# 34 instead of 14 of 38 projection pairs by seven half-size products, with part of the low parts on GpSimd

### Which function is being tuned?

```python
def first_block(x, ...):
    ...
    h2 = rmsnorm(x, g_mlp_norm[l])
    u = jax.nn.relu(jnp.einsum('bsd,df->bsf', h2, w_ff_up[l]))      # 1024 -> 4096
    x = x + jnp.einsum('bsf,fd->bsd', u * u, w_ff_down[l])
    return x

def second_block(x, ...):
    ...
    gate, up = _split_cols(rmsnorm_2(x, norm_ffn[l]) @ w_gate_up[l], (D_FF_2, D_FF_2))   # 1024 -> 2 x 2816
    x = x + (jax.nn.silu(gate) * up) @ w_down[l]
    return rmsnorm_2(x, norm_final)
```

### What does the change do?

The strings `SEVEN` say, for each group, which pairs go by seven products: 6 of 16 in the first block become 14, and 4 of 11 gate and up pairs in the second block become 10 each, so 14 of 38 become 34. The turned activations are made beside the first three tiles of each feed-forward part, and their low parts move from VectorE to GpSimd. The table `LOWS` names the products of a seven-product pair whose `wlo` GpSimd makes: 3 of 7 for the pairs of the first block (`up`), 5 of 7 for the gate pairs (`swish`) and 3 of 7 for the up pairs (`times`) of the second. Work left behind at the end of a group is placed earlier in the down projection (`cap=1`).

```diff
-SEVEN = "----" "7-7-" "7-7-" "7-7-", "--7-" "7-7-" "7--"
+SEVEN = "--77" "7777" "7777" "7777", "-777" "7777" "777"
+TURNED = {(0, 1): [("sv_q", 0)], (0, 2): [("sv_t", 0), ("sv_q", 1)], (1, 0): [("sv_t", 1), ("sv_q", 2)],
+          (2, 0): [("sv_t", 2), ("sv_q", 3)], (2, 2): [("sv_t", 3)]}
+LOWS = {"up": (1, 3, 5), "swish": (0, 2, 3, 5, 6), "times": (1, 3, 5)}
...
+    def turned(self, ph, n, g):
+
+        for at in range(3):
+            yield from islice(g, 1)
+            for kind, j in TURNED.get((n, at), ()):
+                yield [st(kind, (ph, j))]
+
-    def after_seven(self, g, hold=False):
-
-        left, self.left7, n, steps = self.left7, [], 0, list(g)
+    def after_seven(self, g, hold=False, cap=3):
+
+        left, self.left7, n, steps = [(min(at, cap), y) for at, y in self.left7], [], 0, list(g)
...
                 order.append(("feed", (len(ops), self.lo_engine)))
+                if i in LOWS[p.ev]:
+                    self.pool_lows.add(len(ops))
                 p.ops[i] = len(ops)
...
+        for n, (kind, what) in enumerate(order):
+            if kind == "feed" and what[0] + 2 in self.pool_lows:
+                order[n] = kind, (what[0], "pool")
         return order
...
-    def seven_turned_lo(ph, j):          # vector_program
...
-            dve.wait_ge(*at("sv_th", (ph, j, n)))
...
+    def seven_turned_lo(ph, j):          # pool_program
+        t = k.seven[ph == "ffn"]
+        q = t["t"]
+        for n in range(4):
+            pool.wait_ge(*at("sv_th", (ph, j, n)))
+            tt(t["tl"][:, 4 * n + j, :], q[n], t["th"][:, 4 * n + j, :].bitcast(F32), ALU.subtract).then_inc(*up("sv_tl", (ph, j, n)))
```

More of the change, by code:

```diff
@@ L138 @@
 SAME = {"act_small": "gs_bcol gs_g gs_ea gs_ercol gs_bgcol gs_scol gs_row ff_row sp_e sp_ln sv_p0 sv_p1 sv_p2 sv_th up_sq",
-        "dve_small": "gs_be gs_neg gs_sp gs_al gs_bl gs_er gs_bg gs_sc sp_abs ff_b ff_lf eps cx0 sv_sum sv_d sv_q sv_tl sv_11 sv_12 sv_21 sv_22",
-        "pe_small": "pe_frow pe_gcol pe_grow", "pe_s": "mp_z xa_s", "pe_pt": "mp_tr pe_xt", "pe_pv": "mp_o pe_xo",
+        "dve_small": "gs_be gs_neg gs_sp gs_al gs_bl gs_er gs_bg gs_sc sp_abs ff_b ff_lf eps cx0 sv_sum sv_d sv_q sv_11 sv_12 sv_21 sv_22",
+        "pool_small": "sv_tl", "pe_small": "pe_frow pe_gcol pe_grow", "pe_s": "mp_z xa_s", "pe_pt": "mp_tr pe_xt", "pe_pv": "mp_o pe_xo",
         "sm_mx": "mp_mx xa_mx", "sm_nm": "mp_nm xa_nm", "sm_rc": "mp_rc xa_rc", "sm_n": "mp_n xa_n",
@@ L454, in __init__ @@
         self.lo_engine = "dve"
-        self.nseven, self.left7, self.last7 = 0, [], {}
+        self.nseven, self.left7, self.last7, self.pool_lows = 0, [], {}, set()
     def paced(self, key, work, *chains):
@@ L845, in ff1 @@
                               [("dve_ev", (name, col, 0))], b=k.f1t[t % 4], t=t, free=free)
-                if c == 0:
-                    yield from islice(g, 1)
-                    yield [st("sv_q", ("mlp", m // 2)) if m % 2 == 0 else st("sv_t", ("mlp", m // 2))]
+                if c == 0 and m < 3:
+                    yield from self.turned("mlp", m, g)
                 yield from self.after_seven(g, m % 2 and SEVEN[0][4 * c + (m + 1) // 2:][:m < 7] == "7")
             yield from self.after_seven(self.residual("w_ff_down", "u1", range(8 * c, 8 * c + 8), "mix2" if c == 3 else None, "norm_mix_2",
-                                                      ("w_ff_up", 4096 - 128, 0)))
+                                                      ("w_ff_up", 4096 - 128, 0)), cap=1)
         yield [st("fence", "gdn")]
@@ L1107, in ff2 @@
                 for n, g in enumerate((gate, times)):
[L1108 to L1112, removed]
+                    if c == 0 and 2 * m + n < 3:
+                        yield from self.turned("ffn", 2 * m + n, g)
                     yield from self.after_seven(g, n and m % 2 and m < nt - 1 and SEVEN[1][4 * c + (m + 1) // 2] == "7")
@@ L1115, in ff2 @@
                 yield [st("tables", None)]
-            yield from self.after_seven(self.residual("w_down_2", "u2", range(8 * c, 8 * c + nt), "fin" if c == 2 else None, None, None))
+            yield from self.after_seven(self.residual("w_down_2", "u2", range(8 * c, 8 * c + nt), "fin" if c == 2 else None, None, None), cap=1)
         halves = [self.gemm("w_down_2", 896, range(16, 22), "u2", "half", None, [("dve_ev", ("w_down_2", 896, 16, c0))], n=T // 2,
@@ L2382, in seven_turned @@
         stt(q[3], x21, g2, q[1], ALU.mult, ALU.subtract).then_inc(*up("sv_q", (ph, j, 3)))
-    def seven_turned_lo(ph, j):
-        t = k.seven[ph == "ffn"]
-        q = t["t"]
-        for n in range(4):
-            dve.wait_ge(*at("sv_th", (ph, j, n)))
-            tt(t["tl"][:, 4 * n + j, :], q[n], t["th"][:, 4 * n + j, :].bitcast(F32), ALU.subtract).then_inc(*up("sv_tl", (ph, j, n)))
     def seven_post(p, i):
@@ L2765, in vector_program @@
             seven_turned(*a)
-        elif kind == "sv_t":
-            seven_turned_lo(*a)
         elif kind == "sv_mm":
@@ L2963, in pool_program @@
             sub(*a)
+        elif kind == "sv_t":
+            seven_turned_lo(*a)
         elif kind in ("sv_ev", "sv_mul") and (kind, a[0].ev) in (("sv_ev", "up"), ("sv_mul", "times")):
```

### Where does the old version spend its time?

One profiled execution on the slowest core, in us unless ns is written; L12 is line 12 of the kernel. 1 busy time (PEld: TensorE's weight loads), 2 busy tenths in 40 slices (PEclk: granted clock), 3 DMA queues, 4 the chain that ended last, 5 costly groups with the idle time before them and its releaser, 6 DMA issues.

```text
span 2163.6 us, 33576 instructions
## 1 busy us (share of the span) xinstructions
PE 2145.8 (99%) x12460; PEld 1765.8 (82%) x12460; DVE 1256.1 (58%) x2298; ACT 1038.3 (48%) x1950; POOL 469.9 (22%) x372
## 2 busy tenths in 40 slices
PE   9999999999999999999999999999999999999998
PEld 7777778888888888878787887777788888888887
DVE  5535664445845546666767335665556458757464
ACT  6655653333534435456657433544435445434244
POOL 2443220001201102354555550000110001101001
PEclk9999999999999999999999999999999999999999
DMA  5223212333333323322222224222234322323332
GB/s 183 79 83 96 67 54 83 97 98 98 94 97 102 100 86 108 99 74 81 62 84 65 64 83 137 84 84 78 77 93 129 112 69 93 103 88 108 97 104 92
DMA packets 107218, 199.31 MB, mean 92 GB/s; under 512 B 11800, under 2 KB 13976, under 8 KB 106800
## 3 DMA queue, kind: packets, MB, share of 16 engines
q1 hardware_dynamic: 107056, 197.16, 29.3%
HBM read 194.97 MB, written 2.15 MB: 91 GB/s over the span
## 4 chain that ended last, share of the span: by engine, by line
PE 97%; DVE 1%; ACT 1%; DMA 1%; issue 0%; SPq 0%; DVEq 0%; ACTq 0%
PE bank L1258 25%; PE bank L1264 24%; PE bank L1260 24%; PE bank L1210 20%; PE bank L1213 3%; PE bank L1279 1%; PE bank L1282 1%; PE bank L1284 1%; DMA stage<-in_wall 0%; DMA x<-in_xT 0%; DVE fout L2277 0%; DVE acc L2277 0%; SPq L2988 0%; ACT sqb L1828 0%; ACT whi L1788 0%
## 5 line engine op out<-in xcount | busy, mean ns | idle before, releaser
L1788 ACT ACTIVATE whi<-stage 128x512 fp32r<-128x512 f32 x668 | 412.9, 625 | 383.9 <-PE bank L1264 331.1
L1258 PE MATMUL bank<-hh,whi 128*128 128x512 f32 x1456 | 585.9, 402 | 0.4 <-ACT bv L1879 0.3
L1264 PE MATMUL bank<-hh,wlo 128*128 128x512 f32 x1456 | 568.7, 391 | 0.4 <-DVE wlo L2277 0.4
L1260 PE MATMUL bank<-hl,whi 128*128 128x512 f32 x1456 | 568.1, 390 | 0.4 <-DVE hl L2280 0.3
L2277 DVE TENSOR_TENSOR wlo<-stage,whi 128x512 fp32r<-128x512 f32 x492 | 378.0, 787 | 63.9 <-ACT whi L1788 59.3
L1264 PEld LDWEIGHTS bank<-hh,wlo 128*128 128x128 f32 x1456 | 273.3, 188 | 60.1 <-DVE wlo L2277 1.5
L1258 PEld LDWEIGHTS bank<-hh,whi 128*128 128x128 f32 x1456 | 273.7, 188 | 58.1 <-issue 3.7
L1260 PEld LDWEIGHTS bank<-hl,whi 128*128 128x128 f32 x1456 | 274.0, 188 | 54.6 <-DVE hl L2280 1.7
L2867 POOL TENSOR_TENSOR wlo<-stage,whi 128x512 fp32r<-128x512 f32 x176 | 239.7, 1371 | 310.1 <-ACT whi L1788 309.7
L2277 DVE TENSOR_TENSOR x<-bank,x 128x512 f32<-128x512 f32 (+1 forms) x81 | 55.5, 685 | 170.3 <-PE bank L1264 170.2
L2867 POOL TENSOR_TENSOR acc<-acc,sqb 128x512 f32<-128x512 f32 x34 | 45.7, 1345 | 278.5 <-ACT sqb L1801 278.5
(11 more groups left out here) (448 smaller groups left out, 3987.3 us busy)
## 6 DMA issues: line engine op xcount, KB each, us to landing
stage<-in_wall SPq DMA_DIRECT2D x682, 256.0 KB, 2.7
gbc<-rows SPq DMA_DIRECT2D x8, 512.0 KB, 3.9
band<-in_toep SPq DMA_DIRECT2D x16, 256.0 KB, 3.5
x<-in_xT SPq DMA_DIRECT2D x8, 256.0 KB, 5.5
fb<-rowsf SPq DMA_DIRECT2D x8, 256.0 KB, 3.7
out_y<-fout SPq DMA_DIRECT2D x8, 256.0 KB, 2.6
memx<-in_memT SPq DMA_DIRECT2D x1, 1024.0 KB, 9.2
memx<-in_mem2T SPq DMA_DIRECT2D x1, 1024.0 KB, 4.8
```

The lines of the kernel that those rows point to most:

```text
L1258: pe.matmul(o, wh, hi, start=j == 0, stop=False)
L1260: pe.matmul(o, wh, lo, start=False, stop=False)
L1264: i = pe.matmul(o, wl, hi, start=False, stop=end)
L1788: act.activation(k.whi[u % NSPLIT][:], k.source(u), ACT.Copy).then_inc(*up("whi", u))
```

### How fast was the old version?

| | |
|---|---|
| median of 3 runs | 2165.33 us (2163.25 to 2165.59) |
| span of the profiled execution | 2163.6 us |
| TensorE matmul busy | 2145.8 us (99%) |
| VectorE busy | 1256.1 us (58%) |
| ScalarE busy | 1038.3 us (48%) |
| GpSimd busy | 469.9 us (22%) |
| share of TensorE in the chain that ended last | 97% |

### What was predicted before the run?

TensorE bounds both feed-forward parts, but VectorE's and GpSimd's shared SBUF time would exceed its time. Second-part losses of 2 to 5, 7 to 10 and 2 to 5 us, less a first-part gain of 1 to 3, gave 2178 us, range 2152 to 2194.

### What happened to the run time?

The kernel now needs 4.3% more time.

The changed kernel takes 2257.64 us (2256.69 to 2259.67) against 2165.46: ratio 1.0432, 95% interval 1.0417 to 1.0446. It is 4% slower. The time lies outside the range that was forecast.

A forecast was written before the change was run, and what follows sets the result against it.

The forecast's parts named there:

- A pair by seven products saves TensorE 0.8 us, 16 us for 20 pairs.: Both feed-forward parts: a pair costs TensorE 10.07 us by seven products, 10.91 as ordinary tiles, if weights come in time.
- The two engines take turns, 25.5 us for a gate pair with its up pair (a set) and 12.1 us for a pair of the first part.: VectorE and GpSimd share SBUF time: 12.6 plus 12.9 us per set against TensorE's 20.1; first part 12.1 against 10.1.
- Lead at a group's start and work behind its end hide 8 to 11 us of each group.: In each group, some 8 to 11 us of the two engines' shared SBUF time would not delay TensorE.
- The second part's groups were to lose 11 to 20 us together: Second feed-forward part: groups of 3, 4 and 3 sets lose 2 to 5, 7 to 10 and 2 to 5 us.
- The first part was to gain 1 to 3 us: First feed-forward part: groups of four pairs come out near even, and the part gains 1 to 3 us.
- On the other side: the waits hide behind the four weight buffers, 2149 us.: Strongest opposing case: four weight buffers hide both engines' waits, TensorE stays fed, 2149 us; chance of any faster result 0.28.

### Why the direction was right and the size was not

The prediction was 2178 us, 12 us slower than before; the kernel takes 2257.6 us, 92 us slower. The main cause of the 92 us is the work given to GpSimd: with all of it given back to VectorE the kernel takes 2202.2 us, 55.4 us less. VectorE and GpSimd take turns at operands in SBUF, and from one start to the next a low part of 128x512 costs 0.60 us on VectorE and about 1.24 on GpSimd. With the 122 weight lows given back to VectorE alone, the kernel takes 2212.8 us. With them left on GpSimd but cut to 8 of 512 columns, in the same order with the same waits, it takes 2199.0.

The prediction's steps, one by one:

- *A pair by seven products saves TensorE 0.8 us, 16 us for 20 pairs.* Right about TensorE: with GpSimd's added work given back and VectorE's lows of the seven products cut to 8 columns, the groups ran at 10.1 us a pair, all but the second part's first, right behind the turned activations (61.9 us for six pairs). In the changed kernel nothing of it was seen, since TensorE waited for weights: 27.7 us for GpSimd's weight lows.
- *The two engines take turns, 25.5 us for a gate pair with its up pair (a set) and 12.1 us for a pair of the first part.* The turns are borne out: the same VectorE sums took 1.33 us on average beside GpSimd's full lows and 0.69 beside the lows cut to 8 columns. The group times meet the sums (101.2 us for four sets is 25.3 each, 47.6 us for four pairs 11.9 each), but in part by chance, as the next step shows.
- *Lead at a group's start and work behind its end hide 8 to 11 us of each group.* This step failed. Four sets were to need 102 us less 8 to 11, and took 101.2; three sets 76.5 less 8 to 11, and took 75.1 and 74.5; four pairs 48.4 us, to come out near the 42.0 of before, and took 47.6. The groups came out only 1 to 2 us below the full sums. Some of the work did fall outside: the group of four sets holds 36 of its 40 GpSimd operations, and what it holds on SBUF operands adds up to about 93 us at the undisturbed lengths (77 of 0.60 us, 7 of 0.34, 36 of 1.24). But for about 11 of its 101.2 us neither engine had an SBUF operation running (VectorE waited there 7.6 us for high parts and 6.4 for TensorE), and this idle time was not in the sum. What fell behind the end was not free either: the down projections became 7.9 us longer. The second part's groups were to lose 11 to 20 us together; counted without the three tiles they lost 39 (75.1 + 101.2 + 74.5 against 64.2 + 83.9 + 63.7). The first part was to gain 1 to 3 us; its groups lost 17.0, and 19.5 with the two pairs of its first group. (The prediction's terms also add up to 8 to 19 us, and not to 8 to 17.)
- *The turned activations.* They were left out of the sum. The three tiles beside which they are made took 30.0 and 29.3 us instead of 16.3 each, 27 us together. In the trace VectorE's next block of turned activations waits for GpSimd's lows of the block before (idle for 4.98 and 4.99 us at 570 and 579 us), those stand in GpSimd's queue behind the low part of a tile's result, and the weights' lows for TensorE stand behind them all on VectorE. With only these lows back on VectorE the stretches took 22.9 and 24.1 us, and the kernel 7.8 us less.
- *On the other side: the waits hide behind the four weight buffers, 2149 us.* Not borne out, and not without GpSimd's added work either: the kernel then still took 2202.2 us, 37 more than before. VectorE's own work for a set is then 22 lows and sums, 6 gatings and scalings and 10 operations of half size, 28 x 0.60 + 10 x 0.34 = 20.2 us. TensorE needs 20.1. The group of four sets took 86.9 us with VectorE busy for 84.1. That is 10.9 us a pair, what two ordinary tiles cost.

So 37 us stay without GpSimd's added work. By the starts of the matmuls they are 13.8 us in the three tiles beside the turned activations, 11.4 in the groups, 13.1 in the down projections, and about 1.5 less elsewhere. Two runs, each on top of that, took part of it away, and no run combines them. Cutting VectorE's lows of the seven products to 8 columns gave 26.4 us (2175.8 us): the groups ran faster than before by 15.7 us together, but 14.4 us stayed in the three tiles of the two parts and 11.3 in the down projections. Making the turned activations beside eight tiles, with four pairs as ordinary tiles again, gave 17.3 us (2185.0 us). The longer down projections were not tried alone. In that last run the one behind a group ending in ordinary tiles took 43.5 us as before, and those of the first part behind seven-product pairs 45.5, so they come with the work that such a pair leaves behind; whether its earlier place in the down projection (`cap=1`) matters stays open.

The Trainium skill, "Perfetto Trace Analysis", section "Optimizing Scalar/DVE Operations", says that offloading operations between GpSimd and VectorE "might not help". Here it cost 44.8 us for 122 lows, 0.37 us each.

### What carries over to other kernels?

Before work moves from VectorE to GpSimd, add up what both need of SBUF as one engine's time, stretch by stretch, leave out VectorE's operations that read PSUM, and compare the sum with the bounding engine. If it is over, take off nothing for lead and overhang that no trace has shown: here the groups took the whole sum but for 1 to 2 us, since what fell outside was made up by idle time inside. A scheme that saves the bounding engine 8% pays only where the engine that prepares its operands has room in the same stretch; pairs that alternated with ordinary tiles had left VectorE that room.

### What did the runs show of the hardware?

TensorE's clock fell in the middle of the kernel. In the changed kernel's group of four sets, TensorE waited 2.04 us for a GpSimd low, ran 12 matmuls, waited 1.69 us again, and went on at half the pace (timeline of TensorE):

```profile
2021.21 0.39 PE L1221 MATMUL bank<-hh,wlo 128*128 128x256 f32 x1 [2.04 <-POOL wlo L2869]
2021.43 0.28 PE L1221 MATMUL bank<-hh,whi 128*128 128x256 f32 x1
2021.55 0.28 PE L1221 MATMUL bank<-hl,whi 128*128 128x256 f32 x1
...
2024.58 0.58 PE L1221 MATMUL bank<-th,wlo 128*128 128x256 f32 x1 [1.69 <-POOL wlo L2869]
...
2025.18 0.41 PE L1221 MATMUL bank<-tl,whi 128*128 128x256 f32 x1
2025.39 0.41 PE L1221 MATMUL bank<-th,wlo 128*128 128x256 f32 x1
```

Stretches of 2 us there (the granted clock stands behind GpSimd's busy time):

```profile
2020.00:2022.00 2.00, 0.79 (x6) 0.80 (x7) 2.00 (x4) 1.41 (x3) 2.00 (x2) 1.00 0.00 0
...
2024.00:2026.00 2.00, 1.42 (x6) 1.42 (x7) 1.30 (x2) 0.63 (x1) 2.00 (x2) 0.50 0.16 39
2026.00:2028.00 2.00, 2.00 (x12) 2.00 (x11) 2.00 (x4) 0.63 (x1) 0.32 (x2) 0.50 0.64 223
```

At 0.50 (1.2 GHz) a matmul of 256 columns takes 0.21 us from start to start, at 1.00 (2.4 GHz) 0.12. So waits cost more than their length: while TensorE was slow, ScalarE in turn waited for it (1.44 and 1.93 us at 2027 and 2030 us). Over the whole execution the mean granted clock was 0.989 in the changed kernel, against 0.999 with GpSimd's added work given back. TensorE's busy time for the same 13180 matmuls was 2167.9 us against 2149.9. An estimate from this is that some 18 of the 55 us that GpSimd's added work cost came by way of the lower clock; it was not isolated.

A second point: the profile counts the time in which an operation is held up as its busy time. VectorE's sums showed 1.33 us on average instead of 0.69. With GpSimd's lows cut to 8 columns the same 2364 VectorE instructions were busy for 1277.6 us, and in the changed kernel for 1382.8: a share of 61% that reads as more work and is in part waiting.
